# An attention stage pipelined item by item instead of head pair by head pair

### Which function is being tuned?

```python
q, k, v, u, gv = ab_project(h, w_in)                      # 512 tokens
kc, vc = h_ctx @ w_in[:, NA_DIM:AB_QKV]                   # 256 context tokens
s_loc = einsum(q_r, k_r) * scale + bias                   # 8 heads of 64, window of rows and columns
s_ctx = einsum(q_r, k_ctx) * scale
p = softmax(concatenate([s_loc, s_ctx]))                  # kernel: all 512 + 256 keys, masked by a table
a = einsum(p_loc, v_r) + einsum(p_ctx, v_ctx)
gvc = normalize(gv)                                       # 4 groups of 128 columns, chunks of 128 tokens
g = u * (einsum('gpq,bnqgc->bnpgc', w_s, gvc) + b_s)
y = concatenate([a, g]) @ w_out
```

### What was edited?

The loop goes by single items, with scores four items ahead (four PSUM banks in turn) and one bank for context scores in place of two. A group of four items (two heads, two query tiles, 256 columns) takes the place of the pair for `probs_t` and the value products, and these are issued three at a time behind the transposes and scores of each item of the group that follows. The copy of the attention output goes by 256 columns. GpSimd adds the mask to the bias tables. In the prologue the gated products use two banks and are issued one tile ahead of their transposes, VectorE's gates alternate with the bias additions, and the load of the window comes first.

```diff
@@ -619,18 +619,9 @@
 def mix(nc, m, a):
     items = [(pair, t, e) for pair in range(HEADS // 2) for t in range(TT) for e in range(2)]
-    steps = len(items) // 2
-    in_flight = 6
+    count, in_flight = len(items), 6
+    group_items, span = 4, 2 * P
     with ExitStack() as scope:
...
-        probs_t = scope.enter_context(nc.sbuf_tensor("probs_t", [P, 2, KEYS_ALL // P, SEQ], F32))
+        probs_t = scope.enter_context(nc.sbuf_tensor("probs_t", [P, 2, 2, KEYS_ALL // P, span], F32))
...
-        turn_bank, out_bank = (6, 7), 7
-        mixed_bank, g_turn_bank = 7, 6
-        def scores_bank(s, e):
-            return m.psum[:, 2 * (s % 2) + e, :]
-        def ctx_bank(e):
-            return m.psum[:, 4 + e, 0:CTX]
+        ctx_bank, turn_bank, out_bank = 4, (6, 7), 5
+        mixed_bank, g_turn_bank = (5, 7), 6
+        def scores_bank(i):
+            return m.psum[:, i % 4, :]
+        def turned_columns(i):
+            group = i // group_items
+            t, e = items[i][1] % 2, items[i][2]
+            return probs_t[:, group % 2, e, :, t * P:(t + 1) * P]
         @block.sync
         def _(sp):
+            sp.dma_start(window[:], a["window"]).then_inc(m.mix_consts_landed, 16)
             sp.dma_start(w_s[:], a["gm_w_s_t"].rearrange("g q p -> q g p")).then_inc(m.mix_consts_landed, 16)
             sp.dma_start(b_s[:], a["gm_b_s_t"]).then_inc(m.mix_consts_landed, 16)
-            sp.dma_start(window[:], a["window"]).then_inc(m.mix_consts_landed, 16)
             for head in range(HEADS):
...
-                    last = dve.scalar_tensor_tensor(m.gate_rows[:, t, cols], m.psum[:, mixed_bank, cols],
+                    last = dve.scalar_tensor_tensor(m.gate_rows[:, t, cols], m.psum[:, mixed_bank[t % 2], cols],
...
             def bias_scores(i):
                 pair, t, e = items[i]
                 head = 2 * pair + e
-                if t == 0:
-                    dve.wait_ge(m.table_landed[head % 4], 32 * (head // 4 + 1))
-                    mask = window[:].unsqueeze(1).to_broadcast([P, TAB, GRID_W])
-                    m.vector.link(dve, dve.tensor_tensor(table[:, head % 4], table[:, head % 4], mask, ALU.add))
-                dve.wait_ge(m.scores_ready[e], i // 2 + 1)
+                dve.wait_ge(m.table_masked, head + 1)
+                dve.wait_ge(m.scores_ready, i + 1)
                 slot = i % in_flight
...
-                dve.tensor_tensor(logits[:, slot, 0:SEQ], scores_bank(i // 2, e), rows, ALU.add).then_inc(m.scores_biased, 1)
+                dve.tensor_tensor(logits[:, slot, 0:SEQ], scores_bank(i), rows, ALU.add).then_inc(m.scores_biased, 1)
                 dve.wait_ge(m.scores_biased, i + 1)
...
             def take_turned(i):
-                pair, t, e = items[i]
                 dve.wait_ge(m.probs_turned, 2 * i + 1)
-                if t == 0 and pair >= 1:
-                    dve.wait_ge(m.heads_out_ready, 2 * pair)
-                dve.tensor_copy(probs_t[:, e, 0:4, t * P:(t + 1) * P],
+                group = i // group_items
+                if group >= 2:
+                    dve.wait_ge(m.heads_out_ready, 2 * (group - 1))
+                dve.tensor_copy(turned_columns(i)[:, 0:4, :],
                                 m.psum[:, turn_bank[0], :].rearrange("p (c q) -> p c q", c=4)).then_inc(m.turned_taken_vector, 1)
             bias_scores(0)
+            gate(0)
             bias_scores(1)
-            gate(0)
+            gate(1)
             bias_scores(2)
-            bias_scores(3)
-            for t in range(1, TT):
-                gate(t)
             invert_sum(0)
-            invert_sum(1)
-            for s in range(steps):
-                take_turned(2 * s)
-                if s + 1 < steps:
-                    invert_sum(2 * s + 2)
-                    invert_sum(2 * s + 3)
-                take_turned(2 * s + 1)
-                if s + 2 < steps:
-                    bias_scores(2 * s + 4)
-                    bias_scores(2 * s + 5)
+            gate(2)
+            gate(3)
+            for i in range(count):
+                if i + 1 < count:
+                    invert_sum(i + 1)
+                if i + 3 < count:
+                    bias_scores(i + 3)
+                take_turned(i)
         @block.gpsimd
         def _(pool):
-            for i in range(1, len(items), 2):
+            def mask_table(head):
+                pool.wait_ge(m.table_landed[head % 4], 32 * (head // 4 + 1))
+                mask = window[:].unsqueeze(1).to_broadcast([P, TAB, GRID_W])
+                pool.tensor_tensor(table[:, head % 4], table[:, head % 4], mask, ALU.add).then_inc(m.table_masked, 1)
+            def normalise(i):
                 slot = i % in_flight
                 pool.wait_ge(m.inv_sum_ready, i + 1)
                 pool.tensor_scalar(logits[:, slot, :], logits[:, slot, :], row_sum[:, slot:slot + 1], None,
                                    ALU.mult).then_inc(m.probs_normal[1], 1)
+            pool.wait_ge(m.mix_consts_landed, 48)
+            for head in range(4):
+                mask_table(head)
+            for i in range(1, count, 2):
+                normalise(i)
+                if i in (9, 11, 17, 19):
+                    mask_table(4 + (9, 11, 17, 19).index(i))
...
             act.activation(moments[:, :, 1], moments[:, :, 1], ACT.Sqrt).then_inc(m.gv_std_ready, 1)
             def take_ctx(i):
-                e = i % 2
-                act.wait_ge(m.scores_ready[e], i // 2 + 1)
+                act.wait_ge(m.scores_ready, i + 1)
-                act.copy(logits[:, i % in_flight, SEQ:KEYS_ALL], ctx_bank(e)).then_inc(m.ctx_scores_taken, 1)
+                act.copy(logits[:, i % in_flight, SEQ:KEYS_ALL], m.psum[:, ctx_bank, 0:CTX]).then_inc(m.ctx_scores_taken, 1)
...
             def take_turned(i):
-                pair, t, e = items[i]
                 act.wait_ge(m.probs_turned, 2 * i + 2)
-                if t == 0 and pair >= 1:
-                    act.wait_ge(m.heads_out_ready, 2 * pair)
-                act.copy(probs_t[:, e, 4:6, t * P:(t + 1) * P],
+                group = i // group_items
+                if group >= 2:
+                    act.wait_ge(m.heads_out_ready, 2 * (group - 1))
+                act.copy(turned_columns(i)[:, 4:6, :],
                          m.psum[:, turn_bank[1], 0:CTX].rearrange("p (c q) -> p c q", c=2)).then_inc(m.turned_taken_scalar, 1)
+            def take_heads(group):
+                act.wait_ge(m.heads_out_ready, 2 * (group + 1))
+                part = slice(group % 2 * span, (group % 2 + 1) * span)
+                act.copy(m.cols[:, group // 2, part], m.psum[:, out_bank, part]).then_inc(m.heads_out_taken, 1)
...
-            take_ctx(0)
-            take_ctx(1)
+            for i in range(4):
+                take_ctx(i)
+            exponentials(0)
             take_g_columns(0)
-            take_ctx(2)
-            take_ctx(3)
-            exponentials(0)
             exponentials(1)
             take_g_columns(1)
-            exponentials(2)
-            exponentials(3)
             normalise(0)
             take_g_columns(2)
             take_g_columns(3)
-            for s in range(steps):
-                take_turned(2 * s)
-                if s + 1 < steps:
-                    normalise(2 * s + 2)
-                take_turned(2 * s + 1)
-                if s + 2 < steps:
-                    take_ctx(2 * s + 4)
-                    take_ctx(2 * s + 5)
-                pair, t, _ = items[2 * s]
-                if t == TT - 1:
-                    act.wait_ge(m.heads_out_ready, 2 * (pair + 1))
-                    act.copy(m.cols[:, pair, 0:SEQ], m.psum[:, out_bank, :]).then_inc(m.heads_out_taken, 1)
-                if s + 2 < steps:
-                    exponentials(2 * s + 4)
-                    exponentials(2 * s + 5)
-        def scores(pe, s):
-            pair, t, _ = items[2 * s]
-            if s >= 2:
-                pe.wait_ge(m.scores_biased, 2 * (s - 1))
-            for e in range(2):
-                part = slice(e * HEAD_DIM, (e + 1) * HEAD_DIM)
-                pe.matmul(scores_bank(s, e), m.q_cols[part, pair, t * P:(t + 1) * P], m.k_cols[part, pair, 0:SEQ],
-                          start=True, stop=True)
-        def ctx_scores(pe, s):
-            pair, t, _ = items[2 * s]
-            if s >= 1:
-                pe.wait_ge(m.ctx_scores_taken, 2 * s)
-            for e in range(2):
-                part = slice(e * HEAD_DIM, (e + 1) * HEAD_DIM)
-                pe.matmul(ctx_bank(e), m.q_cols[part, pair, t * P:(t + 1) * P], m.k_cols[part, pair, SEQ:KEYS_ALL],
-                          start=True, stop=True).then_inc(m.scores_ready[e], 1)
+            for i in range(count):
+                if i % group_items == 0 and i >= 2 * group_items:
+                    take_heads(i // group_items - 2)
+                if i + 2 < count:
+                    exponentials(i + 2)
+                if i % 2 and i + 1 < count:
+                    normalise(i + 1)
```

(109 more changed lines are left out.)

### What did one profiled run look like?

The page is one execution under the profiler, slowest core; times in us unless marked ns, Lnnn a source line. Parts: engine busy times, 40 slices in busy tenths (PEclk is TensorE's granted clock), DMA queues, the critical chain, the costliest instruction groups (busy, mean ns, idle before and its releaser), DMA issues. The chain is left out here.

```text
span 3715.1 us, 29955 instructions
## 1 busy us (share of the span) xinstructions
PE 3076.0 (83%) x7692; PEld 1327.7 (36%) x7692; DVE 2225.1 (60%) x4968; ACT 1038.3 (28%) x3101; POOL 1271.7 (34%) x1104
## 2 busy tenths in 40 slices
PE   7989669889997787777777999978999777778776
PEld 2344334334443232232223444434444223223222
DVE  4320466656666676676664343865666677667667
ACT  1011341323333333333331100232333233333332
POOL 0000120444344445545540000243444444544553
PEclk8999779899999999999998999999999999999999
DMA  9921204999999999999995112799999999999998
GB/s 347 344 89 68 56 11 172 383 392 416 416 419 418 418 392 422 422 411 421 422 422 225 68 46 68 263 393 394 416 416 420 422 418 404 422 422 412 422 422 333
DMA packets 236867, 1229.91 MB, mean 331 GB/s; under 512 B 20065, under 2 KB 53601, under 8 KB 105116
## 3 DMA queue, kind: packets, MB, share of 16 engines
q0 software_dynamic: 147456, 1073.81, 70.1%
q1 hardware_dynamic: 86976, 150.65, 11.5%
q10 hardware_dynamic: 2332, 4.22, 0.3%
HBM read 1222.28 MB, written 6.32 MB: 331 GB/s over the span
## 5 line engine op out<-in xcount | busy, mean ns | idle before, releaser
L1437 PE MATMUL psum<-weight_ring,ctx_cols 128*128 128x512 f32 x2048 | 954.7, 610 | 235.2 <-ACT ctx_cols L1314 235.1
L1181 DVE CUSTOM_DVE_ANT_0 weight_ring<-weight_ring,xm_rows 128x1024 f32<-128x1024 f32 x512 | 625.3, 1226 | 359.0 <-DMA weight_ring<-in_peer_uv,current 323.1
L1138 POOL DMA_INDIRECT weight_ring<-in_peer_uv,current x480 | 570.3, 1188 | 682.7 <-PE psum L1437 618.4
L1437 PEld LDWEIGHTS psum<-weight_ring,ctx_cols 128*128 128x128 f32 x2048 | 376.9, 192 | 776.9 <-issue 388.3
L1437 PE MATMUL psum<-rows_ring,ctx_cols 128*128 128x512 f32 x1024 | 504.4, 616 | 107.8 <-ACT ctx_cols L1314 107.8
L1437 PE MATMUL psum<-mod_rows,ctx_cols 128*128 128x512 f32 x1024 | 505.1, 617 | 104.7 <-ACT ctx_cols L1314 104.6
L1306 ACT ACTIVATE dots<-dots 128x2 f32<-128x2 f32 x512 | 104.1, 203 | 1709.3 <-DVE dots L1181 1709.3
L1181 DVE CUSTOM_DVE_ANT_0 rows_ring<-rows_ring,xm_rows 128x1024 f32<-128x1024 f32 x256 | 314.6, 1229 | 232.7 <-DMA rows_ring<-in_peer_uv,current 209.2
L1181 DVE CUSTOM_DVE_ANT_0 mod_rows<-mod_rows,xm_rows 128x1024 f32<-128x1024 f32 x256 | 313.8, 1226 | 226.5 <-DMA mod_rows<-in_peer_uv,current 207.5
L1138 POOL DMA_INDIRECT rows_ring<-in_peer_uv,current x240 | 285.1, 1188 | 320.4 <-PE psum L1437 285.9
L1138 POOL DMA_INDIRECT mod_rows<-in_peer_uv,current x240 | 281.3, 1172 | 319.2 <-PE psum L1437 278.1
(11 more groups left out here) (218 smaller groups left out, 2740.9 us busy)
## 6 DMA issues: line engine op xcount, KB each, us to landing
wq<-in_peer_wq SPq DMA_DIRECT2D x32, 1024.0 KB, 25.1
weight_ring<-in_mod_w SPq DMA_DIRECT2D x12, 2048.0 KB, 14.5
front_ring<-in_mod_w SPq DMA_DIRECT2D x12, 2048.0 KB, 15.0
weight_ring<-in_hy_w_in SPq DMA_DIRECT2D x6, 2048.0 KB, 7.8
weight_ring<-in_ab_w_in SPq DMA_DIRECT2D x5, 2048.0 KB, 8.0
weight_ring<-in_peer_uv,current POOLq DMA_INDIRECT x480, 12.4
spectrum_saved<-cols ACTq DMA_DIRECT2D x16, 256.0 KB, 5.9
weight_ring<-in_ab_w_out SPq DMA_DIRECT2D x2, 2048.0 KB, 8.4
```

What stands on the lines that cost most here:

```text
L1138: pool.indirect_dma_start(out=ring[slot], out_offset=None, in_=table, in_offset=bass.IndirectOffsetOnAxis(ap=index, axis=0)).then_inc(m.ro ...
L1181: dve.tensor_tensor_reduce(out=u, in0=u, in1=m.xm[:, t, :], scale=1.0, scalar=0.0, op0=ALU.mult, op1=ALU.add, accum_out=dots[:, n % RING:n ...
L1437: mm = pe.matmul(m.psum[:, 2 * (t % 2) + half, :], diagonal[:, slot, :], v_part[slot][:, half * HALF:(half + 1) * HALF], start=False, stop ...
```

### How long did it take before?

| what | before |
|---|---|
| median of the timed runs | 3721.3 us |
| profiled execution | 3716.89 us, its span 3715.1 us |
| busy share of the span: TensorE, VectorE, ScalarE, GpSimd | 83%, 60%, 28%, 34% |
| mean granted TensorE clock | 0.956 of full speed |
| six transposes of one item: at the fastest, at the slowest | 0.84 us, 1.54 us |
| mask of one bias table, on VectorE | 1.08 us |
| multiply by the inverse sum: ScalarE, GpSimd | 0.94 us, 2.20 us |
| copy of the transposed blocks: VectorE, ScalarE | 0.69 us, 0.36 us |

### What did the forecast say?

The prediction took the attention stage to bound the kernel, since the next products start only behind it. Saving 19 us in its loop and 5 us in the prologue gave 3721.3 - 24 = 3697 us, range 3682 to 3714.

### Did it help?

The edit saved 1.2% of the run time.

The kernel takes 3675.0 us (median of 4 runs, 3667.68 to 3680.79) in place of 3718.5 us (4 runs, 3714.82 to 3722.86): 43.5 us less, ratio 0.9882, 95% interval 0.987 to 0.9895. The profiled execution took 3676.32 us, its span is 3674.2 us.

What follows compares the result with a forecast made beforehand.

Steps and rivals of the forecast that it cites:

- The change fills those holes; an item then costs what the fuller engine needs.: Attention loop: TensorE, busy 43.07 of 60 us, and VectorE, 39.65, lose their idle time; the fuller engine sets an item's cost.
- 3.05 us, with handovers about 3.5.: Attention loop: TensorE's transposes, value products and scores take 3.05 us an item at full clock, about 3.5 us with handovers.
- Thirty-two items take 112 us and the last products 3 us.: Whole attention loop: 112 us for the items plus 3 us for the last products, against 134.2 us, so 19 us saved.
- I take 5 us saved: Prologue ahead of the loop: fewer VectorE masks and serial waits, though GpSimd's mask delays the first two items; 5 us saved.
- The rival of the clock: Attention loop: at half TensorE clock an item takes 5.4 us, the loop 173 us, the kernel about 3757 us; slower 0.07.

### Why the prediction missed, and what made the kernel faster

The forecast was 3697 us, 24 us less: 19 us from the loop and 5 us from the stretch ahead of it, within 3682 to 3714 us. It came out at 3675 us. The direction and the place were right, and the sum was 21 us short of the 45.1 us that the stage lost. Three terms were mis-sized: all 32 items stood at the price of a full one (9.9 us), each item carried handovers between the engines (4.9 us), and the stretch ahead of the loop was to save 5 us where it saved 10.8.

**The main cause.** The attention loop fell from 134.2 to 99.95 us because TensorE no longer waits in it (38.5 us idle before, 1.4 us after), and so its granted clock stays at 1.00 in place of 0.77 through more work. No part that was tried alone does this; the part that the runs isolate is the single-item order on VectorE and ScalarE. TensorE's new order by single items, with scores four items ahead and deferred products, was measured together with the new banks and the new order ahead of the loop, but with VectorE and ScalarE in their old steps of two items, the masks on VectorE, and five matmuls added ahead of the loop so that it began at full clock: TensorE idled 12.5 us, and the loop took 130.6 us. The single-item order on VectorE and ScalarE, put in as the only difference, took the loop to 99.8 us and the kernel from 3701.5 to 3672.1 us: 11 us less idle time, and 19 us by TensorE's records running at full clock. In the old order ScalarE's 0.35 us copy, for which TensorE waits, stood behind the exponentials of the two items of the next step, and those behind VectorE's additions and maxima for them; with masks in that chain TensorE idled 1.99 us, and its clock fell for some 10 to 17 us behind it. The masks' move to GpSimd is a second guard of the same path, and nearly as good: with the masks there, TensorE idled only 6.3 us in the old order of the two engines, which cost 0.78 us per four items once the clock was full, some 5 us in the whole loop by an estimate from that (that kernel entered its loop at half clock, and took 3694.9 us for it). The new order needs no such guard: with it, masks on VectorE cost nothing in a loop entered at full clock. Without both the loop is at 130 us.

Of the parts tried alone in the old kernel, moving the context scores up gave 3714.3 us, 4 us less; TensorE still waited for ScalarE's copy, up to 4.8 us at a time. Deferring the value products gave 3720.2 us, no gain, with 27.9 us of such waits; but there the context scores, run one behind the other for want of a bank, cost TensorE 10 to 18 us more, so what deferring alone is worth stays open. Filler matmuls that raised the old kernel's clock to between 0.91 and 0.95 gave 3722.0 us, so the clock without the order does not do it at that price. The new order of VectorE and ScalarE without TensorE's was not tried, so whether it would do alone stays open.

**"The change fills those holes; an item then costs what the fuller engine needs."** Right. The forecast had both engines at 3.05 us an item; the fuller one is TensorE, with 3.30 us an item and no wait in between, where VectorE works 2.55 and has 0.75 us to spare. Spreading the value products between the transposes is not what fills the holes: as one block of 24 records for each group the kernel took 3672.2 us, no slower. Six records between other work take 1.01 us, a quarter of the block 0.69 us. The Trainium skill, in TensorEngine Tiling (Array Packing), section Key Properties, says that a change of tiling mode drains TensorE; the 0.3 us more that each piece takes agrees with it, since the products use 64 columns and the transposes and scores 128. The runs do not show the drain by itself.

**"3.05 us, with handovers about 3.5."** Too high. The parts were 0.84 for transposes (0.81 measured), 1.31 for scores (1.48) and 0.9 for products (1.01; the old block, 6.41 us for eight items, gives 0.80), together 3.05 (3.30); but the 0.45 us of handovers on top do not exist in a loop whose full engine never waits. The 24 full items took 79.09 us in place of 24 x 3.5 = 84, 4.9 us less.

**"Thirty-two items take 112 us and the last products 3 us."** This is the step that failed most. All items were given the full price, but the first four have no products behind them (9.99 us for four, against 14) and the last four make no scores (8.06 us against 14): 4.0 and 5.9 us. With the 4.9 us above, and 0.2 us in the last block, this is the 15 us between the forecast loop of 115 us and 99.95.

**"I take 5 us saved" ahead of the loop.** Measured were 10.8 us (36.4 to 25.6). The forecast feared that the mask on GpSimd would delay the first items, and at the start it did: the first addition of a bias began 12.9 us into the stage before and 14.1 after, since a mask takes 2.08 us on GpSimd and 1.08 on VectorE. (The Trainium skill, GPSIMD Engine Reference, section Engine selection, gives about twice VectorE's time for additions with two inputs; the trace agrees, 2.08 against 1.08 us.) From there to the first transposes it was 23.5 us before and 11.5 after. VectorE had waited 5.8 us for the gated products, which now stand one tile ahead in a second bank, and waits 0 us; and of its four bias additions the last now stands behind all gates, with no mask between them. Which of these carries how much was not run apart.

**The rival of the clock.** The strongest way to a slower kernel was seen in TensorE's clock: at half of it 5.4 us an item and 3757 us. That state exists and is dearer, 6.23 us an item; the 5.4 us had the products at 1.3 us, less than twice the forecast's own 0.9, and they took 1.90 us (450.20 to 452.10 us). The state came at the start of the loop and lasted 42.8 us when all masks were put back on VectorE (3686.9 us). Five added matmuls ahead of the loop, where TensorE had waited, took the kernel from 3686.9 to 3672.1 us. That the forecast's 3.05 us could take the full clock for granted was therefore in part luck: a loop without waits kept a full clock where it had one, but did not always begin with one. The kernel after entered its loop at full clock in the one execution that has a trace; its four timings (3667.7 us at a mean clock of 0.972 to 3680.8 us at 0.965) leave open whether it always does.

### What carries over to other kernels?

Where several engines each idle a third of a loop, look for a small operation that stands in program order behind a large one of another item: it ties the engines into one chain, and ordering each engine by single items, oldest work first, unties it. Count a pipeline's first and last items by the work that they really have. Where the engine that sets the pace has a clock that falls when it waits, a wait can cost several times its length (behind waits of 1.99 us TensorE ran 10 to 17 us at half clock, a loss of 5 to 8 us each by estimate), and work moved elsewhere can look dear or cheap only by what it does to the clock: compare the granted clock of the stretch before naming a cause.

### What was not expected of the hardware?

- TensorE's half clock can last through tens of microseconds without a wait. At the start of the loop it was busy for 42.78 of 42.80 us with all masks on VectorE, and for 29.77 of 29.80 with the old order on VectorE and ScalarE, while the granted clock was 0.52 and 0.50 (the 1.2 GHz level), and only then rose to 1.00. In both it had waited in two places shortly ahead (2.14 and 2.04 us; 1.32 and 2.15 us). The Trainium skill, TensorE: Matmul & The Clock Gate, Part 1, calls the slow state the default, which activity lifts. The fall behind waits agrees with that; what lifted the clock after 29.8 and 42.8 us of the same transposes, 64-row scores and 64-column products, and not sooner, the runs do not show.
- Inside a loop the same showed behind one wait: after 1.99 us of idle time the transposes still ran at full clock (0.85 us), the scores behind them no longer (1.72 us), and 16.0 us of uninterrupted work then had a granted clock of 0.52. An earlier wait of 1.75 us in the same loop was not followed by a fall (scores 1.12 us).
- Value products of 256 columns with 64 output rows take 0.11 us a record in a block of 24 (2.74 us) and 0.17 us in pieces of six (1.01 us).
